# Hybrid attention trunk: column sums, roots and inverses of the first norm in two PSUM banks, four single-tile pieces, own staging for early panels, early steps reordered

**Trace summary.** How to read it: one execution, slowest core, us unless ns; L and a number is a source line. 1 busy time by engine, 2 the same in 40 slices (tenths; PEclk the granted TensorE clock), 3 DMA queues, 4 the chain that set the end, 5 groups by cost and what they waited for, 6 DMA issues and landing times.

```text
span 418.9 us, 8562 instructions; the slowest of 8 cores (414.2 to 418.9 us)
## 1 busy us (share of the span) xinstructions
PE 373.1 (89%) x3201; PEld 289.2 (69%) x3201; DVE 310.5 (74%) x733; ACT 223.2 (53%) x497; POOL 91.9 (22%) x101
## 2 busy tenths in 40 slices
PE   0079859999999999999999998999998998899994
PEld 0057738855688557884488776989887887786661
DVE  1897898978667936675227467898899898787775
ACT  2455447273735435352226365778786797554633
POOL 0237904050403030042020003222121231100000
PEclk9998969999999999999999999999999999999998
DMA  6668341622131511101040445755445536848102
GB/s 158 203 178 252 116 139 63 203 77 75 54 99 50 152 50 52 30 24 50 0 77 8 140 144 186 237 176 173 158 152 175 166 116 209 295 120 280 55 0 101
DMA packets 31282, 52.30 MB, mean 125 GB/s; under 512 B 1770, under 2 KB 20874, under 8 KB 31242
## 3 DMA queue, kind: packets, MB, share of 16 engines
q1 hardware_dynamic: 31242, 51.76, 39.7%
HBM read 50.47 MB, written 1.28 MB: 124 GB/s over the span
## 4 chain that ended last, share of the span: by engine, by line
PE 79%; DVE 13%; ACT 3%; issue 2%; DMA 2%; SPq 0%; DVEq 0%; ACTq 0%
PE bank L1344 36%; PE bank L1337 21%; PE bank L1317 5%; PE bank L1427 4%; PE bank L1442 4%; PE bank L1380 3%; DVE x_stage L1128 3%; DMA w_stage<-w_v 2%; PE bank L1405 2%; DVE probs_t L1227 2%; DVE w_ring L1120 1%; DVE square_sums L1112 1%; PE bank L1303 1%; PE bank L1341 1%; PE bank L1407 1%
## 5 line engine op out<-in xcount | busy, mean ns | idle before, releaser
L1344 PE MATMUL bank<-h_own,w_ring 128*128 128x256 f16 (+1 forms) x792 | 93.0, 274 | 1.0 <-issue 1.0
L1344 PEld LDWEIGHTS bank<-h_own,w_ring 128*128 128x128 f16 x792 | 76.8, 98 | 12.5 <-issue 1.2
L1337 PE MATMUL bank<-wv,h_chunks 128*128 128x260 f16 x672 | 77.8, 277 | 0.0
L1344 PE MATMUL bank<-h_chunks,wk 128*128 128x512 f16 (+1 forms) x384 | 74.1, 352 | 0.0
L1337 PEld LDWEIGHTS bank<-wv,h_chunks 128*128 128x128 f16 x672 | 66.4, 99 | 10.7 <-issue 0.5
L1120 DVE SCALAR_TENSOR_TENSOR w_ring<-w_stage,w_ring 128x1024 f16<-128x1024 f32 x42 | 54.8, 1304 | 9.4 <-ACT w_ring L953 6.5
L1344 PEld LDWEIGHTS bank<-h_chunks,wk 128*128 128x128 f16 x384 | 37.5, 98 | 34.0
L1056 DVE SCALAR_TENSOR_TENSOR keys<-bank,bias,keys 64x512 f16<-64x512 f32 (+1 forms) x40 | 25.7, 643 | 30.8 <-ACT keys L892 30.1
L892 ACT ACTIVATE keys<-bank,bias 64x512 f16<-64x512 f32 (+1 forms) x40 | 23.9, 598 | 43.4 <-PE bank L1344 43.0
L819 POOL TENSOR_SCALAR w_ring<-w_stage 128x1024 f16<-128x1024 f32 x19 | 20.9, 1102 | 98.0 <-PE bank L1344 98.0
L1128 DVE SCALAR_TENSOR_TENSOR x_stage<-x_stage,data,rms 128x256 f32<-128x256 f32 (+1 forms) x80 | 39.5, 565 | 0.4
(11 more groups left out here) (152 smaller groups left out, 616.0 us busy)
## 6 DMA issues: line engine op xcount, KB each, us to landing
w_stage<-w_p SPq DMA_DIRECT2D x46, 512.0 KB, 3.6
x_stage<-x_tiles SPq DMA_DIRECT2D x17, 512.0 KB, 5.3
c_row<-forget_c SPq DMA_DIRECT2D x8, 576.0 KB, 4.9
w_out_stage<-w_p SPq DMA_DIRECT2D x8, 512.0 KB, 6.2
c_row<-forget_c SPq DMA_DIRECT2D x8, 448.0 KB, 4.8
w_stage<-w_v SPq DMA_DIRECT2D x4, 520.0 KB, 9.6
x_own<-x_own SPq DMA_DIRECT2D x1, 1024.0 KB, 11.9
out<-result_rows SPq DMA_DIRECT2D x4, 256.0 KB, 2.1
```

The source lines that it names most:

```text
L1337: ins = pe.matmul(dst[:, 0:2 * VP], h_of(c, a)[:, k, t * P:(t + 1) * P], wv16[:, b, k, 2 * g * VP:2 * (g + 1) * VP], **flags)
L1344: ins = pe.matmul(dst[:, 0:n_cols], w[a][:, k, :], h_of(c, b)[:, k, 0:n_cols], **flags)
```

**Starting point.**

| | us |
|---|---|
| median of 3 runs | 421.73 |
| lowest, highest run | 420.47, 449.71 |
| span of the profiled execution (slowest core, 5) | 418.9 |
| TensorE busy | 373.1 (89%) |
| VectorE busy | 310.5 (74%) |
| ScalarE busy | 223.2 (53%) |
| GpSimd busy | 91.9 (22%) |
| spans of the eight cores | 414.2 to 418.9 |
| mean granted TensorE clock, both dies | 0.987, 0.986 |
| TensorE busy, 0 to 20 us, 20 to 30 us | 0.80, 6.20 |
| TensorE busy, 50 to 60 us, 60 to 80 us | 4.15, 20.00 |

**Computes.**

```python
h = rms_norm(x, g_pre)                       # x * rsqrt(mean(x*x) + eps) * g, per row
z = jnp.einsum('bsd,dp->bsp', h, w_in) + b_in
qa, ka, va, ga, qf, kf, vf, gf, fz, ma, mb = split_columns(z)
ya = swa_sink_attention(qa, ka, va, sinks, rel_bias) * silu(ga)
yb = forgetting_attention(qf, kf, vf, log_sigmoid(fz)) * silu(gf)
merged = sigmoid(ma) * (ya @ w_br_a) + sigmoid(mb) * (yb @ w_br_b)
x = x + rms_norm(merged @ w_out, g_post)
```

**Modification.** Column sums, root and reciprocal of a piece now live in one of two PSUM banks (4 and 5, by turns), instead of a job's bank and the SBUF tile `rms`, and the eight scalings read the factor there. Tiles 3 and 4 become pieces of their own; the four first pieces lie in four half buffers. The high and low halves of the first two pieces are made in two steps of four feature slices. Value panel 3 and the four key panels get staging of their own, so that the first eight panels wait for no buffer. GpSimd makes the low halves of value panels 0, 1 and 3 (before: 1 and 2). The loads have another order. The first value job is cut in two parts, its passes with the low weights coming later. The preparation of some query zeros and constants on GpSimd moves into chunk 1. The steps of chunk 0 stand in another order.

```diff
-PIECES = [[0], [1]] + [[t, t + 1] for t in range(3, NB + 1, 2)] + [[2]]
-FIRST = 3
+PIECES = [[0], [1], [3], [4]] + [[t, t + 1] for t in range(5, NB + 1, 2)] + [[2]]
+FIRST = 4
+HALVED = 2
+LO_FIRST = 3
...
+OWN_PLACE = 8
...
+        first = ("v", 0, 0)
+        self.jobs.append(first)
         square(0)
+        add(("ss", 0))
         split(("v", 0))
-        job(("ss", 0))
         add(("norm", 0))
         split(("v", 1))
+        add(("hilo", 0))
         square(1)
-        add(("hilo", 0))
-        job(("ss", 1))
-        add(("norm", 1))
         split(("v", 2))
         split(("v", 3))
-        self.jobs.append(("v", 0, 0))
-        add(("job", ("v", 0, 0)))
+        add(("job_hi", first))
+        add(("ss", 1))
+        add(("norm", 1))
+        add(("job", first))
+        split(("k", 0))
         add(("hilo", 1))
-        add(("evac", ("v", 0, 0)))
-        split(("k", 0))
-
-        between = [step for step in stages(2) if step] + stages(3)
-        for i, (slot, g) in enumerate([(0, 1), (1, 0), (1, 1)]):
-            job_and_stage(("v", slot, g))
-            split(("k", i + 1))
-            if i == 0:
-                add(("rel",))
-        add(("prepare",))
-        for j in range(PAIRS):
-            job_and_stage(("k", 0, j))
-            if j == 2:
-                split_ahead()
+        add(("evac", first))
+
+
+        split(("k", 1))
+        plain(("v", 0, 1))
+        square(2)
+        plain(("v", 1, 0))
+        square(3)
+        split(("k", 2))
+        split(("k", 3))
+        add(("ss", 2))
+        plain(("v", 1, 1))
+        add(("norm", 2))
+        self.jobs.append(("k", 0, 0))
+        add(("job", ("k", 0, 0)))
+        add(("hilo", 2))
+        add(("evac", ("k", 0, 0)))
+        add(("ss", 3))
+        add(("norm", 3))
+        plain(("k", 0, 1))
+        add(("hilo", 3))
+        square(4)
+        plain(("k", 0, 2))
+        split_ahead()
+        add(("ss", 4))
+        plain(("k", 0, 3))
+        add(("norm", 4))
+        between = [None, ("hilo", 4)]
+        add(("rel",))
...
+                if c == 1 and i == 1:
+                    add(("prepare",))
...
-        self.pool_panels = [q for q in self.panels if q[0] == "k" or q in (("v", 1), ("v", 2))]
+        self.pool_panels = [q for q in self.panels if q[0] == "k" or q in (("v", 0), ("v", 1), ("v", 3))]
...
+    w_stv = place("w_stage_v3", [P, KT * VP], F32, at)
+    w_stk = place("w_stage_keys", [P, PAIRS, KT * P], F32, [v_at + NB // 2 * H * 2 * DH * 2])
...
+        def factor_bank(p):
+            return bank[4 + p % 2]
+
+        def k_halves(p):
+
+            return [slice(0, KT // 2), slice(KT // 2, KT)] if p < HALVED else [slice(0, KT)]
...
             load_x(0)
             sp.dma_start(data[:, :], data_c).then_inc(consts_loaded, 16)
             load_w(0)
+            load_w(1)
             load_x(1)
-            load_w(1)
-            load_w(2)
+            for n in range(2, 6):
+                load_w(n)
+            load_x(2)
+            load_x(3)
+            load_w(6)
+            load_w(7)
+            load_x(4)
+            for n in range(OWN_PLACE, OWN_PLACE + WST):
+                load_w(n)
...
+                elif st[0] == "ss":
+                    p = st[1]
+                    sums_of = factor_bank(p)[:, 0:piece_width(p)]
+                    act.wait_ge(summed, p + 1)
+                    act.activation(sums_of, sums_of, ACT.Sqrt, bias=eps[:, :], scale=1.0 / D).then_inc(rooted, 1)
...
-                    act.wait_ge(normed_h, KT * (p + 1))
-                    act.activation(h_of(c, 0)[:, :, cols], xs[:, p % 2, :, 0:piece_width(p)], ACT.Copy).then_inc(h_hi, 1)
+                    for ks in k_halves(p):
+                        act.wait_ge(normed_h, KT * p + ks.stop)
+                        act.activation(h_of(c, 0)[:, ks, cols], xs[:, x_buffer(p), ks, x_columns(p)], ACT.Copy).then_inc(h_hi, 1)
...
-            dve.wait_ge(consts_loaded, 16)
-            dve.wait_ge(prepared, 4)
...
+                    if p == 0:
+                        dve.wait_ge(consts_loaded, 16)
+                    dve.wait_ge(rooted, p + 1)
+                    chain(dve.reciprocal(factor_bank(p)[:, 0:w], factor_bank(p)[:, 0:w]))
                     for k in range(KT):
-                        dve.scalar_tensor_tensor(out=xs[:, p % 2, k, 0:w], in0=xs[:, p % 2, k, 0:w],
-                                                 scalar=data[:, D_G + k:D_G + k + 1], in1=rms[:, 0:w],
+                        x_k = xs[:, x_buffer(p), k, x_columns(p)]
+                        dve.scalar_tensor_tensor(out=x_k, in0=x_k,
+                                                 scalar=data[:, D_G + k:D_G + k + 1], in1=factor_bank(p)[:, 0:w],
                                                  op0=ALU.mult, op1=ALU.mult).then_inc(normed_h, 1)
...
+            def first_job(part):
+
+                dst = job_bank(("v", 0, 0))
+                passes = ((0, 0), (1, 0)) if part == 0 else ((0, 1),)
+                if part == 0:
+                    for i in range(2):
+                        pe.wait_ge(w_hi, plan.act_hi.index(("v", i)) + 1)
+                for a, b in passes:
+                    if (a, b) == (0, 0):
+                        pe.wait_ge(h_hi, highs_through(0))
+                    elif a:
+                        wait_h(pe, 0)
+                    else:
+                        for i in range(2):
+                            wait_split(pe, ("v", i))
+                    for k in range(KT):
+                        ins = pe.matmul(dst[:, 0:2 * VP], h_of(0, a)[:, k, 0:P], wv16[:, b, k, 0:2 * VP],
+                                        start=(a, b, k) == (0, 0, 0), stop=(a, b, k) == (0, 1, KT - 1))
+                if part:
+                    ins.then_inc(projected, 1)
...
+                if st[0] == "ss":
+                    p = st[1]
+                    pe.wait_ge(sq_summed, tiles_before(p + 1))
+                    if p >= 2:
+
+                        pe.wait_ge(normed_h, KT * (p - 1))
+                    pe.matmul(factor_bank(p)[:, 0:piece_width(p)], ones[:, :], ssq[:, x_columns(p)], start=True, stop=True
+                              ).then_inc(summed, 1)
```

More of the change, by code:

```diff
@@ L206, in job_and_stage, with plain @@
             if stage and stage[0] == "ss":
-                job(stage)
+                add(stage)
+        def plain(j):
+            self.jobs.append(j)
+            add(("job", j))
+            add(("evac", j))
+        first = ("v", 0, 0)
+        self.jobs.append(first)
         square(0)
+        add(("ss", 0))
         split(("v", 0))
-        job(("ss", 0))
         add(("norm", 0))
         split(("v", 1))
+        add(("hilo", 0))
         square(1)
-        add(("hilo", 0))
-        job(("ss", 1))
-        add(("norm", 1))
         split(("v", 2))
         split(("v", 3))
-        self.jobs.append(("v", 0, 0))
-        add(("job", ("v", 0, 0)))
-        add(("hilo", 1))
-        add(("evac", ("v", 0, 0)))
-        split(("k", 0))
-        between = [step for step in stages(2) if step] + stages(3)
-        for i, (slot, g) in enumerate([(0, 1), (1, 0), (1, 1)]):
-            job_and_stage(("v", slot, g))
-            split(("k", i + 1))
-            if i == 0:
-                add(("rel",))
-        add(("prepare",))
-        for j in range(PAIRS):
-            job_and_stage(("k", 0, j))
-            if j == 2:
-                split_ahead()
+        add(("job_hi", first))
[3 more added lines that the diff above has]
+        split(("k", 0))
+        add(("hilo", 1))
+        add(("evac", first))
[25 more added lines that the diff above has]
+        add(("rel",))
         for c in range(1, len(CHUNKS)):
@@ L425, in build @@
     ssq = place("square_sums", [P, PW], F32)
-    rms = place("rms", [P, PW], F32)
     wkv_at = top[0]
@@ L437, in build @@
     sq_ch = place("squares", [P, 2, 2, KT, 4 * DH], F32, [hch_at[0]])
+    at = [q_at]
+    w_stv = place("w_stage_v3", [P, KT * VP], F32, at)
+    w_stk = place("w_stage_keys", [P, PAIRS, KT * P], F32, [v_at + NB // 2 * H * 2 * DH * 2])
     at = [hch_at[1]]
@@ L505, in build @@
         offsets_loaded = sem("offsets_loaded")
+        x_first = [sem(f"x_loaded_piece{p}") for p in range(FIRST)]
         x_loaded = [sem(f"x_loaded{b}") for b in range(2)]
         w_loaded = [sem(f"w_loaded{b}") for b in range(WST)]
+        w_own_loaded = [sem(f"w_own_loaded{n}") for n in range(WST, OWN_PLACE)]
         prepared = sem("prepared")
@@ L513, in build @@
         band_done = sem("band_done")
+        rooted = sem("rooted")
+        summed = sem("summed")
         squared = sem("squared")
@@ L597, in piece_columns, with x_buffer, x_columns, wait_x @@
             return c, slice(at, at + piece_width(p))
+        def x_buffer(p):
+            return p // 2 if p < FIRST else p % 2
+        def x_columns(p):
+            return slice(p % 2 * P, (p % 2 + 1) * P) if p < FIRST else slice(0, piece_width(p))
+        def wait_x(eng, p):
+            if p < FIRST:
```

(104 more changed lines are left out.)

**Effect.** Change in run time: +8.2%.

| | before | after |
|---|---|---|
| runs, median (us) | 421.73 (three runs at first) | 455.52 (454.95 to 456.31, six runs) |
| ratio | | 1.0824, interval 1.0739 to 1.091 |
| span of the profiled execution | 418.9 | 453.5 |
| mean granted clock of TensorE | 0.986 | 0.907, 0.911 (the two dies) |
| VectorE busy, 20 to 60 us | 35.3 | 27.8 |

The number can't be understood without one fact: in all six runs of the changed kernel one to four pairs of cores stood at a mean clock near 0.91, while other pairs, where there were any, kept 0.97 and took 421.6 to 425.6 us; and the kernel before, run three times more beside it, took 446.04, 448.14 and 448.31 us.

What follows compares the result with a forecast made beforehand. TensorE, starved in the first 58 us, was taken as the bound: a head 8 us earlier and most of a 5.85 us gap won, about 5 us idle given back, about 10 us net, hence 411 us, range 404 to 418.

Steps and rivals of the forecast that it cites:

- what is won by then should reach the end: From chunk 1's first job, TensorE is busy nearly without a break, so time won before it, about 10 us, shortens the total.
- The head starts earlier, and the scalings get short: Start of kernel: first projection near 14.5 us instead of 22.47; eight scalings about 2 us (128 wide), 3.3 us (256 wide).
- GpSimd's low halves of seven panels end near 35 us, ahead of the last key job: Chunk 0: own staging lets GpSimd make low halves consecutively, 2.08 us each from 12.3 us on.
- The wide piece's reduction ends at 45 us, TensorE idles about 5 us for it, and chunk 1 starts at 48.5: End of chunk 0: column sum waits for the reduction ahead of the last key job; start moves from 58.3, about 10 us won.
- VectorE's 39 us of work: Before chunk 1: six reductions at 1.9 us, five norms and evacuations, in order, putting the wide piece's reduction end at 45 us.
- From chunk 1 on TensorE is fed, and later norms are off its path: From chunk 1's first job on: TensorE busy nearly without a break, later norms off its path; no loss given.
- What is won or lost by then reaches the end: From chunk 1 to the end: the about 10 us won by its start should carry through to the total.
- The rival that the forecast named, scalings that stay slow with the factor in PSUM: Norms stay at 5 and 8 us, VectorE falls 8 us further behind, time about 419 us; no separate chance given.

Runs made afterwards that it cites:

- the change as it is on the third chip: The changed kernel, unaltered, run again on a third chip beside the kernel before: 425.8 to 426.7 us, ratio 1.0122; 435 to 437 us in three runs with one pair low.

**Why the prediction was wrong.**

The forecast was 411 us, from 421.73, within 404 to 418. Measured were 455.52.

**The main cause of the measured 8%: TensorE's granted clock, which the change does not bring down by itself.** In the profiled execution of the changed kernel the clock stood at 0.81 of full speed, between its levels of 1.2 and 2.4 GHz, from about 90 to 245 us, where the kernel before had 1.00. 160 us at 0.82 instead of 1.00 are about 29 us. Within the same six runs, pairs of cores that kept a mean clock of 0.97 took 421.6 to 425.6 us and the others 449.8 to 454.5. TensorE got through 797 matmuls between 100 and 240 us; in a later run of the same changed kernel 1008, at 1.00. Run again on two chips, the changed kernel took 431 and 426 us undisturbed, that is with no pair of cores at a low clock: ratios of 1.012 (1.0087 to 1.0154) and 1.0122 (1.007 to 1.0174) to the kernel before. The low clock struck no pair of 24 with the change on one of them and none of 68 without, on the other 3 pairs in 24 with the change and 8 in 44 without. In the first measurement it struck 18 pairs in 24 with the change, and the kernel before, run three times beside it, took 446 to 448 us itself, 7 to 9.5 us less than the change. What starts the low clock stays open, and so does why it struck so often in that measurement, whose chip is not on record. Moving GpSimd's preparation late in the kernel before, which copies the new idle, left the clock at 1.00 from 100 us on in the profiled run, and shrinking both idles did not prevent an occasional low pair. The step of the prediction that this concerns is "what is won by then should reach the end": it had no term for the clock.

The Trainium skill ("TensorE: Matmul & The Clock Gate", section "Seeing it yourself") describes a peak-current limiter that takes a die to 13/16 of the clock once three of its cores run dense matmuls. The level agrees, 0.81 in the rows. The condition does not hold so here: eight cores ran their projections for 140 us at 1.00, and the low clock often took single pairs of cores while their neighbours on the die kept 0.97 or more; the measurement decides.

**The change itself makes the kernel 1.2% slower, about 5 us, instead of 2.5% faster.** Step by step:

- *The head starts earlier, and the scalings get short.* Right. The first projection started at 14.24 us (forecast 14.5, before 22.47). Eight scalings 128 wide took 2.16 us although GpSimd worked beside them (forecast 2, before 4.95 beside a busy GpSimd). Eight 256 wide took 3.22 us (forecast 3.3, before 7.82 beside a busy GpSimd and 3.26 beside an idle one); GpSimd stood idle beside these, so they do not show the same. The slowness of before sat in single instructions: with both inputs in SBUF a 256-wide scaling took up to 2.35 us where a subtraction of GpSimd, 2.17 us long, ran beside it, and 0.48 us alone; with the factor in PSUM none of the slowest core's 88 took over 0.481 us. No run put the factor back into SBUF alone, so this rests on the traces. The Trainium skill ("SBUF — State Buffer", section "SBUF: two separate sides") says that VectorE and GpSimd share a port pair that one of them holds for its whole instruction when a VectorE operation has two SBUF inputs and GpSimd reads SBUF. The trace agrees: the slowed scalings last about as long as the whole instruction of GpSimd beside them (2.35 beside 2.17 us).
- *GpSimd's low halves of seven panels end near 35 us, ahead of the last key job.* They ended at 39.9 us, still ahead of it.
- *The wide piece's reduction ends at 45 us, TensorE idles about 5 us for it, and chunk 1 starts at 48.5.* This step failed. The reduction ended at 51.1 us, TensorE idled 8.3 us, and chunk 1 started at 57.22, against 58.29 before: 1 us won instead of 10. The forecast had laid VectorE's 39 us of work end to end. It had only 34.8 us of work up to there and stood idle for the other 10 us since its first instruction, since each piece passes through a ring of engines in one common order. ScalarE squares the wide piece only behind the high half of tile 4, which waits for tile 4's scalings (they end at 45.29 us), so the squares began at 46.29. VectorE's longest wait, 3.5 us up to 28.66 us, was for a value job that TensorE ran in part at its lower level (clock 0.50 from 22.8 to 27 us): 48 matmuls in 8.16 us instead of 5.48. That reading is of the trace; no run moved the squares alone. The rest went to the clock: behind 8.3 us without work TensorE ran most of the last key job, 24 matmuls, at 0.50 too, in 4.51 us instead of 2.78. With that column sum put behind the key job, and the preparation early, the idle was 3.3 us shorter, but only 1 us was gained: the wait for the reduction remained, 5.7 us, and the slow stretch behind it fell on the first matmuls of chunk 1.
- *From chunk 1 on TensorE is fed, and later norms are off its path.* This step failed, and is the reason why the change loses. The diff moves GpSimd's preparation (four memsets, two small casts) behind the low half that GpSimd makes at 65.7 us. The squares of chunk 2's first piece wait for it, since they overwrite an input of it: ScalarE waited 8.61 us, then came two squares, two reductions, and TensorE idled 6.1 us and restarted at its lower level (48 matmuls in 6.84 us where they take 5.48). With the preparation alone put back, the time was 7.5 us lower on the same chip (423.4 against 430.9 us) and below the kernel before, 0.9944 (0.9926 to 0.9963). With the preparation alone moved late in the kernel before, it rose by 8.6 us (430.1 against 421.5). Had the reader of the diff followed the wait for this preparation that stands in ScalarE's step of squares, the row of before would have priced it: those squares started at 68.65 us, ahead of where the preparation can end.
- *What is won or lost by then reaches the end.* Right but for the clock. The first column sum of chunk 2 ran at 75.69 us before; at 73.57, 71.56 and 80.51 us with the preparation put back, with the later sum as well, and with the change as it is on the third chip. Differences of -2.1, -4.1 and +4.8 us, the last with 1.4 us more for the restart; the spans differ from 418.9 by -2.8, -4.8 and +6.0.

So the chain is: head faster by 8.2 us; 7.2 of it lost again in waits before chunk 1; 1.5 gained, because TensorE's slow stretch now lies ahead of chunk 1 (its first 72 matmuls take 8.15 instead of 9.62 us); 7.5 lost to the late preparation, idle and restart. That makes 5 us more than before, and, apart from the change, some 29 us go to the clock. The rival that the forecast named, scalings that stay slow with the factor in PSUM, was not what happened. Without the late preparation and with the later sum the rest of the change is worth 1.0% (0.9897, 0.9857 to 0.9937), about 4 us, two fifths of what was forecast for the whole.

**What to carry to other kernels.**

When a helper task is moved within an in-order engine, list all waits on its semaphore, on every engine, and put its new end beside the start of the work that waits; here a 5 us job of an almost idle engine cost 7.5 us, more than was left of what the head had won. Do not sum an engine's work end to end to forecast a stage in which a piece goes round several engines: follow the last piece from engine to engine. And before a ratio of some per cent is put down to a change, compare the granted clock of all cores over the same stretch, and the count of matmuls in it.

**What was not expected of the hardware.**

Eight cores can run dense projections for 140 us at a granted clock of 1.00, or at 0.81, with the same program. The cores fall in pairs (0 and 1, 2 and 3, and so on): one to four pairs at once in the changed kernel, one or two in the kernel before, in the runs whose cores are on record. The cost ranged from about 8 to about 60 us.

A VectorE operation of two SBUF inputs can slow GpSimd as well: its scaling of a panel took 1.06 us beside the scalings that read PSUM, and 1.50 and 2.05 us where VectorE made low halves from two SBUF tiles. Which of the two waits differs: below, VectorE's operation at 18.40 us took 1.27 us and GpSimd's 2.05, while in the kernel before GpSimd's scaling at 15.23 us took 1.06 us and VectorE's beside it 1.19 instead of 0.34.

```profile
13.61 3.01 DVE L1229 TENSOR_TENSOR h_own<-x_stage,h_own 128x512 f16<-128x512 f32 x2 [0.90 <-ACT h_own L1049]
...
14.58 1.50 POOL L917 TENSOR_SCALAR w_stage<-w_stage 128x1040 f32<-128x1040 f32 x1
...
18.40 1.27 DVE L1210 SCALAR_TENSOR_TENSOR wv<-w_stage,wv 128x1040 f16<-128x1040 f32 x1
...
18.54 2.05 POOL L917 TENSOR_SCALAR w_stage_v<-w_stage_v 128x1040 f32<-128x1040 f32 x1
```
